# A hybrid mLSTM / HGRN2 layer: the projections of an HGRN head in the order f, q, x_m, z, with ScalarE and VectorE reordered to suit

**Profile.** The page is one execution under the profiler, slowest core; times in us unless marked ns, Lnnn a source line. Parts: engine busy times, 40 slices in busy tenths (PEclk is TensorE's granted clock), DMA queues, the critical chain, the costliest instruction groups (busy, mean ns, idle before and its releaser), DMA issues.

```text
span 1244.9 us, 22316 instructions; the slowest of 8 cores (1232.6 to 1244.9 us)
## 1 busy us (share of the span) xinstructions
PE 934.9 (75%) x5295; PEld 504.7 (41%) x5354; DVE 691.3 (56%) x1610; ACT 537.4 (43%) x1134; POOL 374.5 (30%) x456
## 2 busy tenths in 40 slices
PE   3989888887678878589987777867663877667767
PEld 2446444443244433244544444544441444334323
DVE  4333555563356663364356776666434578788515
ACT  3553555553454441245464455555324433333123
POOL 4111222223204453101123324333212355554400
PEclk9997999998889988799988799888876889898889
DMA  9271111122243225822623443334215355323373
GB/s 205 66 125 33 35 35 35 35 34 35 34 68 52 34 52 154 201 109 85 102 33 90 95 97 61 73 93 102 53 40 108 92 133 123 95 80 105 106 154 152
DMA packets 78807, 106.36 MB, mean 85 GB/s; under 512 B 4731, under 2 KB 63739, under 8 KB 78558
## 3 DMA queue, kind: packets, MB, share of 16 engines
q0 software_dynamic: 16960, 39.85, 20.4%
q1 hardware_dynamic: 61726, 65.08, 16.9%
HBM read 117.78 MB, written 26.98 MB: 116 GB/s over the span
## 4 chain that ended last, share of the span: by engine, by line
PE 40%; DVE 19%; issue 16%; ACT 9%; DMA 8%; POOL 3%; DVEq 2%; SPq 1%; POOLq 1%; another core or an unknown queue 1%; ACTq 1%
PE bank L653 18%; DMA s_woB<-w_out 5%; PE bank L638 5%; PE bank L699 4%; DVE s_AC L1571 3%; PE bank L748 2%; PE bank L685 2%; DVE s_t1t L1454 1%; DVE s_SG L1624 1%; DVE s_t1t L1459 1%; POOL s_SQ L1875 1%; DVE s_Cst L1493 1%; DMA s_wr<-w_seq 1%; DVE s_CF L1401 1%; POOLq L307 1%
## 5 line engine op out<-in xcount | busy, mean ns | idle before, releaser
L653 PE MATMUL bank<-s_xnT,s_wr 128*128 128x384 bf16 (+1 forms) x1889 | 427.7, 378 | 100.1 <-ACT s_QS L1020 26.3
L653 PEld LDWEIGHTS bank<-s_xnT,s_wr 128*128 128x128 bf16 x1920 | 189.3, 104 | 273.4 <-issue 158.3
L1097 ACT ACTIVATE s_Stt<-s_SG,s_Rt 128x128 f32<-128x128 f32 x120 | 48.1, 401 | 205.1 <-DVE s_SG L1624 196.5
L1875 POOL TENSOR_TENSOR s_SQ<-s_Oh 128x384 bf16<-128x384 f32 (+1 forms) x40 | 38.3, 957 | 202.5 <-ACT s_Oh L1109 202.5
L1828 POOL DMA_DIRECT2D s_wr<-w_seq x60 | 35.8, 597 | 178.3 <-PE bank L653 107.0
L1624 DVE SCALAR_TENSOR_TENSOR s_SG<-s_SG,s_Rt,bank 128x128 f32<-128x128 f32 x128 | 43.9, 343 | 74.9 <-PE bank L752 45.9
L1240 ACT ACTIVATE s_junk<-s_Y 128x512 bf16<-128x512 f32 x34 | 21.4, 630 | 118.9 <-DVE s_Y L1775 118.3
L748 PE MATMUL bank<-s_Stt,s_QMf 128*128 128x128 f32 x240 | 59.5, 333 | 12.4 <-ACT s_Stt L1097 12.0
L1571 DVE TENSOR_TENSOR_SCAN s_AC<-s_msk,s_A 128x384 f32<-128x384 bf16 (+1 forms) x40 | 42.4, 1059 | 40.8 <-ACT s_A L1038 40.7
L1866 POOL TENSOR_TENSOR s_QMf<-s_QS,s_A 128x512 f32<-128x512 bf16 (+2 forms) x40 | 45.4, 1143 | 61.5 <-ACT s_Rt L1051 47.9
L1886 POOL TENSOR_TENSOR s_On<-s_Oh,s_ssh 128x384 bf16<-128x384 f32 (+1 forms) x40 | 38.1, 962 | 80.4 <-ACT s_ssh L1122 60.1
(11 more groups left out here) (261 smaller groups left out, 2008.5 us busy)
## 6 DMA issues: line engine op xcount, KB each, us to landing
s_wr<-w_seq POOLq DMA_DIRECT2D x60, 512.0 KB, 6.2
s_Y<-x SPq DMA_DIRECT2D x17, 512.0 KB, 7.2
y<-s_Y SPq DMA_DIRECT2D x17, 512.0 KB, 2.6
s_Sst<-sS SPq DMA_DIRECT2D x16, 512.0 KB, 5.6
sSo<-s_Sst SPq DMA_DIRECT2D x16, 512.0 KB, 4.8
s_Cst<-sC SPq DMA_DIRECT2D x16, 512.0 KB, 3.9
sCo<-s_Cst SPq DMA_DIRECT2D x16, 512.0 KB, 3.2
s_xtO<-x SPq DMA_DIRECT2D x9, 512.0 KB, 8.7
```

Of the source, the lines that this page charges most:

```text
L653: m = e.matmul(banks[b][:, 0:n], lhsT=wr[:, slot, k, :], rhs=xnT[:, k, c0:c0 + n], start=k == 0, stop=k == 7)
L1097: e.activation(func=AF.Copy, out=Stt[i % 2][:], in_=SG[:, h, :], scale=Rt[h % 2][:, i:i + 1]).then_inc(*a_tile.up(p, h, i, "St"))
L1875: e.tensor_tensor(out=SQ[:, 0:t1 - t0, :], in0=Oh[:, o:o + t1 - t0, :], in1=Oh[:, o:o + t1 - t0, :], op=ALU.mult).then_inc(*g_post.up(p, h ...
```

**Timings so far.**

- time, median of 3: 1243.77 us
- the profiled execution: 1246.54 us, span of its slowest core 1244.9 us
- TensorE matmuls busy: 934.9 us, 75% of the span
- VectorE busy: 691.3 us, 56%
- ScalarE busy: 537.4 us, 43%
- GpSimd busy: 374.5 us, 30%
- idle time of TensorE before the dense line (L653): 100.1 us, of which released by the silu of queries (ACT s_QS) 26.3 us
- share of the chain that ended last: PE 40%, DVE 19%, issue 16%, ACT 9%, DMA 8%
- granted clock, mean by core: 0.888 to 0.895

**Computes.**

```python
xn = rmsnorm(x, g_norm);  proj = xn @ w_in            # 1024 -> 7 x 1024
xm, zm, om, fh, qh, ih, zh = split(proj)
xc = silu(causal_conv(xm, conv_buf, conv_w, conv_b))  # feeds the mLSTM group
# HGRN2 group: 8 heads of 128, chunks of 64 tokens
logf = log(lb + (1 - lb) * sigmoid(fh)); kh = (1 - lb) * sigmoid(-fh); qs = silu(qh)
def step(S, (q, k, v, f)):
    b = cumsum(f)
    A[t, s] = sum_k q[t] k[s] exp(b[t] - b[s])        # causal
    o = A @ v + (q * exp(b)) @ S
    S = exp(b[-1]) * S + (k * exp(b[-1] - b)).T @ v
oh = rmsnorm(o, h_norm) * silu(zh)
hm = mlstm(...)                                       # from xc and xm
y = rmsnorm(x + concat([hm, oh]) @ w_out, g_final)
```

**Modification.** The fillers, the order in which the weights lie in memory and are loaded, ScalarE's order (silu of queries in steps 2 and 3, logarithms in 3, exponentials in 4 and 5, the root of the head before, `post`, in 5) and VectorE's order (sums, x_m copies, kmod, qmod) are changed. No operation is added or removed. GpSimd's order stays.

```diff
@@ -322,8 +322,8 @@
         def unit_of(p, i):
             return i // 4 if p == 0 else i // 3
 
-        FILL = [[["f0"], ["f1"], ["x0"], ["x1"], ["q0"], ["q1"], ["z0", "c0"], ["z1", "c1"]],
-                [["f0", "f1"], ["f2"], ["x0", "x1"], ["x2"], ["q0", "q1"], ["q2", "c0"], ["z0", "c1"], ["z1", "z2", "c2"]]]
+        FILL = [[["f0"], ["f1"], ["q0"], ["q1"], ["x0"], ["x1"], ["z0", "c0"], ["z1", "c1"]],
+                [["f0", "f1"], ["f2"], ["q0", "q1"], ["q2"], ["x0", "x1"], ["x2", "c0"], ["z0", "c1"], ["z1", "z2", "c2"]]]
 
         def fillers(p, h, s):
             return [(w[0], int(w[1])) for w in FILL[p][s] if h < 7 or w[0] in "xc"]
@@ -331,7 +331,7 @@
 
         wseq = [("f", 0), ("q", 0)] + [("v", c) for c in range(8)] + [("z", 0)]
         for n in range(1, 8):
-            wseq += [("f", n), ("x", n - 1), ("q", n), ("z", n)]
+            wseq += [("f", n), ("q", n), ("x", n - 1), ("z", n)]
         wseq += [("x", 7)]
         for h in range(4):
             wseq += [("m", h), ("zm", 2 * h), ("om", 2 * h), ("zm", 2 * h + 1), ("om", 2 * h + 1)]
@@ -1178,35 +1178,32 @@
                         elif s == 2:
                             if p == 0:
                                 kmt(p, h, 1)
-                            for u in range(nu):
-                                if nx:
-                                    logf(p, h + 1, u)
+                            if nx:
+                                for u in range(nu - 1):
+                                    query(p, h + 1, u)
                         elif s == 3:
                             if p == 1:
                                 out_copy(p, h, 0)
                             if nx:
-                                exps(p, h + 1, 0)
+                                query(p, h + 1, nu - 1)
+                                for u in range(nu):
+                                    logf(p, h + 1, u)
                         elif s == 4:
                             if p == 0:
                                 out_copy(p, h, 0)
                             else:
                                 kmt(p, h, 2)
                             if nx:
-                                exps(p, h + 1, 1)
-                                if p == 1:
-                                    exps(p, h + 1, 2)
+                                exps(p, h + 1, 0)
+                        elif s == 5:
+                            if nx:
+                                for u in range(1, nu):
+                                    exps(p, h + 1, u)
                             if h > 0:
                                 post(p, h - 1)
-                        elif s == 5:
-                            if nx:
-                                query(p, h + 1, 0)
-                                if p == 1:
-                                    query(p, h + 1, 1)
                         elif s == 6:
                             if p == 1:
                                 out_copy(p, h, 1)
-                            if nx:
-                                query(p, h + 1, nu - 1)
                             if p == 1:
                                 conv_silu(p, h, 0)
                                 hs_state(h, 0)
@@ -1708,40 +1705,32 @@
                         elif s == 1:
                             if nx:
                                 diag(p, h + 1)
-                        elif s == 2:
+                        elif s == 3:
                             if nx:
                                 cums(p, h + 1, 0)
-                            if p == 1:
-                                xm(p, h, 0)
-                        elif s == 3:
+                        elif s == 4:
+                            xm(p, h, 0)
                             if nx:
                                 cums(p, h + 1, 1)
                             if p == 1:
                                 xm(p, h, 1)
-                                if nx:
+                                squares(p, h, 0)
+                        elif s == 5:
+                            xm(p, h, nu - 1)
+                            if nx:
+                                if p == 1:
                                     cums(p, h + 1, 2)
+                                kmod(p, h + 1, 0)
+                                qmod(p, h + 1, 0)
+                            if p == 0:
                                 squares(p, h, 0)
                             else:
-                                xm(p, h, 0)
-                        elif s == 4:
-                            xm(p, h, nu - 1)
-                            if nx:
-                                kmod(p, h + 1, 0)
-                        elif s == 5:
-                            if nx:
-                                kmod(p, h + 1, 1)
-                            if p == 0:
-                                squares(p, h, 0)
-                            elif nx:
-                                kmod(p, h + 1, 2)
-                            if p == 1:
                                 hs_mask(h)
                                 hs_q(h)
-                            if nx:
-                                qmod(p, h + 1, 0)
                         elif s == 6:
                             if nx:
                                 for u in range(1, nu):
+                                    kmod(p, h + 1, u)
                                     qmod(p, h + 1, u)
                             if h > 0:
                                 mix(p, h - 1, 0)
@@ -2168,7 +2157,7 @@
     x, zm, om, f, q, v, z = (wi[:, 8 * j:8 * j + 8] for j in range(7))
     seq = [f[:, 0], q[:, 0]] + [v[:, c] for c in range(8)] + [z[:, 0]]
     for n in range(1, 8):
-        seq += [f[:, n], x[:, n - 1], q[:, n], z[:, n]]
+        seq += [f[:, n], q[:, n], x[:, n - 1], z[:, n]]
     seq += [x[:, 7]]
     for h in range(4):
         seq += [wm[:, h], zm[:, 2 * h], om[:, 2 * h], zm[:, 2 * h + 1], om[:, 2 * h + 1]]
```

**Effect.** The edit cost 2.0% of the run time.

The changed kernel takes 1270.71 us (median of 10 runs, 1267.67 to 1278.5) against 1246.86 us for the kernel before (10 runs, 1242.67 to 1250.03). The ratio is 1.0201, 95% interval 1.0176 to 1.0225: 2.0% slower, some 24 us. The profiled execution took 1267.71 us, its slowest core 1266.2 us.

What follows compares the result with a forecast made beforehand. The prediction took TensorE, the busiest engine, to be held up by late ScalarE or VectorE work in the two HGRN stages. Gains of 10 us (second pass) and 2 us (first) gave 1243.8 - 12 = 1232 us, range 1212 to 1256.

Steps and rivals of the forecast that it cites:

- Most of the waits for banks in the second pass, about 8 us per head, should go: Second pass, projections: TensorE's waits for an accumulator bank, 50.8 us in about six heads, should mostly go.
- The late roots cost about 5 us of wait per head: Second pass, tr_o after output 5: post behind the last exponential adds about 5 us of new wait.
- With about 2 us for the mask, the second pass gives back 7 of 8.5 us per head, a gain of 1.5: Second pass: new waits take back about 7 of some 8.5 us; net gain 10 us in seven heads.
- The first pass gains 0.3 us per head: First pass, masked scores: part of 22.6 us of waits goes, part stays in the scan; gain 2 us.
- The strongest way to slower: the late roots plus waits at z0, 1258 us: Second pass: bank waits stay at z0 on top of the norm wait; each head loses 2 us.

**Why the prediction was wrong.**

Forecast was 1232 us, some 1% faster, in a range of 1212 to 1256 us; the kernel took 1270.7 us, 2.0% slower than before.

The main cause: in the second pass ScalarE's roots for the head before (`post`) were moved behind the last exponentials of the next head, which wait for late sums. GpSimd's normalised outputs came late, and TensorE stood at the transpose that needs them. With the roots alone put back ahead of those exponentials, the kernel took 1243.2 us and its second HGRN stage 278.2 us instead of 317.9 us (300.8 us before the change); the idle time before these transposes fell from 47.2 to 1.1 us.

Step by step:

- *Most of the waits for banks in the second pass, about 8 us per head, should go.* Right. They fell from 52.8 to 3.7 us in the stage of one core, 7.0 us in each of seven heads.
- *The late roots cost about 5 us of wait per head.* Right in mechanism and nearly in size: the wait for the normalised outputs was 30.3 us on that core, 4.3 us per head.
- *With about 2 us for the mask, the second pass gives back 7 of 8.5 us per head, a gain of 1.5.* This is the step that failed: 7.0 us per head went and 8.2 came, and TensorE's work itself took 1.9 us longer. The mask cost 12.2 us more, 1.7 us per head, as sized. Two terms were missing. First, the late roots crowd GpSimd's work onto VectorE's: the product of the modified keys took 1633 ns on average against 555 ns before (21 instructions, core 1), one of 4.34 us in each of six heads, and the mix behind it held TensorE 16.9 us, 2.4 us per head. The Trainium skill ("SBUF — State Buffer", section "Who interferes with whom") says that a VectorE instruction with two SBUF inputs and a GpSimd instruction that reads SBUF exclude each other; this trace agrees, 4.34 us beside a block of GpSimd products, and 614 ns on average when the roots are early. Second, the clock. Over the stage the granted clock fell from 0.88 to 0.82, and TensorE was busy 243.7 instead of 230.5 us for the same work. In one head, after a wait of 4.74 us for the normalised outputs, eight matmuls took 2.75 us instead of 1.46 us, at a granted clock of 0.50, the lower of the two levels (1.2 and 2.4 GHz); after a wait of 1.67 us for the masked scores they took 2.77 us. The long waits alone do not account for the fall: with them left and the mask waits cut from 22.5 to 8.9 us (VectorE's first sum moved behind the mask) the clock was 0.86, and with the mask waits left and the long ones gone (the roots put back) it was 0.89; what each costs apart was not measured. The Trainium skill ("TensorE: Matmul & The Clock Gate", Part 1) has it that idleness throttles the array and activity releases it; the rows agree. The prediction counted idle time alone and had no term for either.
- *The first pass gains 0.3 us per head.* Wrong in sign: it lost 9.5 us. I sized the block ahead of the mask of step 4 at 2 us, from the scan that followed an early logarithm; in the head looked at TensorE waited 3.5 us there, since query, table load (1.28 us) and logarithm all follow the last query projection. Moving only VectorE's first sum behind that mask did not help: the mask waits fell by 10.4 us, the waits for the scaled state behind ScalarE's logarithms rose by 11.4 us, and the kernel took 1273.3 us. Mask waits on core 1 went from 29.3 to 36.3 us and TensorE's busy time in the stage from 196.8 to 203.5 us at a clock of 0.88 instead of 0.92. With only the first pass put back to its old orders, on top of the early roots, the stage took 240.3 instead of 255.8 us and the kernel 1225.9 us.
- *The strongest way to slower: the late roots plus waits at z0, 1258 us.* Half right. The roots were the way, but the wait at z0, the next head's first z projection, did not come on top: TensorE comes to z0 only after the transposes, and the longer stop there hid it (3.5 us at z0 with late roots, 22.6 us with early ones).

What the reordering is worth on its own is then visible: with early roots the second stage is 22.6 us shorter than before (300.8 to 278.2), the first 16.5 us longer (239.3 to 255.8), and the sum, -6.1 us, is what the 1243.2 us show against 1249.5 us of the kernel before in those runs. Why early roots lengthen the first pass from 248.8 to 255.8 us was not tried; on core 1 its mask waits rose by 3.9 us, and VectorE's product of the modified queries took 1397 instead of 1119 ns on average, as if it now met GpSimd's block there. That this is the cause is not shown.

**What to carry to other kernels.**

When a small operation feeds another engine (here 0.5 us of roots), find what it stands behind in its in-order queue and when that is released, not how long it takes: put behind operations that wait for another engine, it inherits their wait. Do not offset waits against each other one for one: here 8.2 us of added waits went with 13.2 us of added TensorE time at a lower clock. An engine that starts late may also collide with another in a place where it never ran before. And where one block is found on one engine, look for the same block on its neighbour before moving the first: the sum moved on VectorE only uncovered the logarithms on ScalarE.

**What the runs showed of the hardware.**

A product on VectorE that takes about 0.55 us took 4.34 us while GpSimd ran four groups of products (five instructions) without a gap; it ended 0.4 us after the last of them, which fits a wait for the whole block and not for one instruction. The Trainium skill ("SBUF — State Buffer", section "SBUF: two separate sides") speaks of the lock as held for a whole instruction; here the loser did not get in between instructions either.

The granted clock is part of the price of a schedule: on core 1 the same second stage ran at 0.88 before, 0.82 with the late roots, 0.86 with the late roots and shorter mask waits, and 0.89 with the early roots, with 230.5, 243.7, 235.3 and 226.9 us of busy TensorE.
